# Hybrid decoder block on 8 cores: four idle float32 products at the start, the first 512 gate and up columns with the rows stationary, norm weights and own rows fetched one by one

## The chip, the cores and the metric

The kernel runs on the 8 NeuronCores of one Trainium2 chip, as one program on all of them. Cores 0 to 3 are one die, 4 to 7 the other. Each core has TensorE (matrix products, with a queue of weight loads beside it), VectorE, ScalarE, GpSimd and SyncE (here used for DMA issue alone). The metric is the device time in microseconds of the slowest core; lower is better. A matrix product has a stationary operand, loaded first, and a moving one.

## The reference

One layer (DEPTH is 1) over x of 2048 x 1024, float32, with 256 memory rows. rmsnorm divides a row by the root of its mean square and multiplies by a weight. A mixer of causal pooling and an mLSTM of 4 heads, an output projection; cross-attention of 4 heads into the memory; a gated feed-forward part. Each is added to x after a second rmsnorm.

```python
mix = jnp.concatenate([pool_out, m_out], axis=-1) @ w_out[l]
x = x + rmsnorm(mix, g_mix_post[l])
h = rmsnorm(x, g_xattn_pre[l])
mem_n = rmsnorm(mem, g_mem[l])
x = x + rmsnorm(cross_attention(h, mem_n, wq_x[l], wk_x[l], wv_x[l], wo_x[l]), g_xattn_post[l])
h = rmsnorm(x, g_ffn_pre[l])
x = x + rmsnorm(swiglu(h, w_gate[l], w_up[l], w_down[l]), g_ffn_post[l])
# swiglu: (silu(xn @ wg) * (xn @ wu)) @ wd,  D_FF = 2816
```

## The kernel before

**Split.** Each core owns 256 rows of x (OWN, two tiles of 128, tile 0 and tile 1) and computes the mLSTM state of all rows before them itself. Every large product is done with float32r parts: a value is split in a high part (ScalarE, `advance` at L940, copy at L951 or L949) and a low part (VectorE, `advance` at L1290, difference at L1301 or L1297), and `three` (L411 to L415) multiplies high by high, high by low and low by high.

**Stream of weights.** STREAM lists the weights in units of 128 x 1024 (512 KB). SyncE loads unit n into one of four raw buffers once the low part of unit n-4 is done (L322 to L327), in order. ScalarE and VectorE split units in the order of their own programs, where calls of `advance` and `post(p)` ("all units up to p of POST") stand between the other work. A unit goes to one of eight slots (POST_SLOTS: 0 to 3 are `w_slots`, 4 to 7 `v_slots`) that the unit eight places before has left; `used` counts the units that TensorE is through with, and `need` (L369) makes ScalarE wait for it. In POST, units 12 to 15 are the first memory keys (MK_A), 16 to 23 w_out (OUT_U), 44 to 51 w_o of the attention (WO_U), and from 52 on (FF_U) the feed-forward part: gate and up panel j of 128 columns, and after each pair w_down of the panel before (`ffn_order`, L59).

**Start.** `first_values` (L451) multiplies 4 row tiles by the first value weights as the halves arrive: 48 products for the first slice pair, then full steps.

**Middle.** After the pooling mixer, TensorE (L701 on) computes scores, memory panel 0, `outputs(0)` and `outputs(1)` (L717 to L721, they need the scores' weights that VectorE writes at L1572), memory panels 1 to 3 (24 products each) and then shares of w_out (`share`, L730). VectorE goes through `post(13)`, the product with q_in (L1568), the weights (L1572), `post(17)`, and the norm of the heads (L1606 to L1627). GpSimd issues the fetches of two norm weights, each broadcast to 128 partitions (512 KB), after `s_done`, and of the core's own rows (x_own, 1 MB) after `n_done` (L355 to L360). The weights are read first at L1596, the rows at L1605.

**Into the feed-forward part.** `share(1, ...)` multiplies by w_o; tile 0's four parts end before tile 1's. ScalarE and VectorE form statistics and the next input of a tile (`sub_layer`, L1207 and L1686), TensorE turns it (`turn_rows`, L746: 8 transposes into PSUM), ScalarE takes the high part (`split_rows`) and VectorE the low (`low_rows`) into `turned`. TensorE runs four idle products (L870 to L872) between the last share and `turn_rows(1, 1)`, then gate panel 0 (`gate_high_first`). In the feed-forward part the weight panel is stationary and both tiles' 256 rows move (`ps` gets hidden columns on partitions, rows along the free dimension), so `silu(gate) * up` (L1782 to L1791) is already the stationary operand that `down` (L876) wants. The factor of the row norm (rx) is spread over partitions by `spread_rx` (L738) and multiplied in there.

## Time and profile before

| | us |
|---|---|
| median of 3 runs (602.7 to 619.8) | 604.1 |
| the profiled execution's own time | 603.11 |
| its span, slowest core (3) | 601.3 |
| its spans, cores 0 to 7 | 596.3, 599.4, 596.2, 601.3, 600.4, 598.3, 600.0, 597.6 |
| TensorE busy in the span | 585.0 |
| VectorE busy | 421.7 |
| ScalarE busy | 298.8 |
| 512 KB of w_out, median from issue to landing | 8.3 |
| 512 KB of w_gate, the same | 3.9 |

The profile is of one execution. "Span" is from the first to the last instruction of a core; the execution's own time is a little longer. A busy TensorE is not one at its peak: products are pipelined, and what one costs in a stream is the distance between two starts, not its own duration. "Waits" name the engine and line that ended an idle time. The granted clock is a share of 2.4 GHz. Times within a core are counted from that core's start, and the eight cores are not in step.

### The profile page before, as it was taken

How to read it: one execution, taken by the hardware profiler on the slowest of the kernel's cores; microseconds unless marked ns; L12 is line 12 of the kernel's file. 1: busy time of each engine (PE TensorE's matmuls, PEld its weight loads, DVE VectorE, ACT ScalarE, POOL GpSimd, SP SyncE). 2: the span in 40 equal slices, each digit the busy share in tenths (PEclk: the TensorE clock that was granted, in tenths of full speed). 3: DMA queues.
4: the chain of work that ended last, by engine and by line, in shares of the span. 5: the costliest groups of instructions: out<-in, count | busy, mean ns of one | idle time of the engine just before them, and what ended most of it. 6: DMA issues, size and time to landing. Idle time of an engine off the chain costs nothing.

```text
span 601.3 us, 9891 instructions; the slowest of 8 cores (596.2 to 601.3 us)
## 1 busy us (share of the span) xinstructions
PE 585.0 (97%) x3924; PEld 536.0 (89%) x3924; DVE 421.7 (70%) x709; ACT 298.8 (50%) x504; POOL 8.1 (1%) x24
## 2 busy tenths in 40 slices
PE   5999999999999999999999999999999999999995
PEld 5988998998899889888789988879999999999994
DVE  3759857656735699985898786778766656665565
ACT  5583742453353255564465564557444443444333
POOL 1000000000000001000000000000000000000000
PEclk9999999999999999999899999999999999999998
DMA  7834120022011115539556634523665564545511
GB/s 218 237 111 141 37 88 17 2 71 71 0 71 36 37 36 159 165 108 281 173 169 216 219 114 167 179 102 125 214 207 210 192 210 179 188 164 205 198 49 70
DMA packets 23053, 81.72 MB, mean 136 GB/s; under 512 B 2720, under 2 KB 2720, under 8 KB 23008
## 3 DMA queue, kind: packets, MB, share of 16 engines
q1 hardware_dynamic: 21600, 76.59, 38.6%
q0 software_dynamic: 1264, 4.46, 2.6%
q8 instruction: 31, 0.51, 0.3%
q14 instruction: 14, 0.11, 0.1%
q10 hardware_dynamic: 144, 0.05, 0.0%
HBM read 80.04 MB, written 1.05 MB: 135 GB/s over the span
## 4 chain that ended last, share of the span: by engine, by line
PE 89%; DVE 5%; DMA 3%; ACT 2%; issue 1%; SPq 0%; DVEq 0%; ACTq 0%
PE ps L413 22%; PE ps L414 22%; PE ps L415 22%; PE ps L424 7%; PE ps L425 7%; PE ps L522 2%; DMA raw<-in_w_out 2%; DMA raw<-in_x 1%; PE ps L508 1%; DVE conv L1429 1%; PE ps L552 1%; PE ps L538 1%; PE ps L871 1%; PE ps L752 1%; DVE conv L1497 0%
## 5 line engine op out<-in xcount | busy, mean ns | idle before, releaser
L1301 DVE TENSOR_TENSOR v_slots<-raw,v_slots 128x1024 fp32r<-128x1024 f32 (+1 forms) x59 | 70.8, 1223 | 25.1 <-ACT v_slots L951 24.9
L1301 DVE TENSOR_TENSOR w_slots<-raw,w_slots 128x1024 fp32r<-128x1024 f32 x58 | 69.5, 1222 | 23.4 <-ACT w_slots L951 23.3
L951 ACT ACTIVATE v_slots<-raw 128x1024 fp32r<-128x1024 f32 (+1 forms) x59 | 60.2, 1051 | 1.8 <-DMA raw<-in_w_v 1.6
L951 ACT ACTIVATE w_slots<-raw 128x1024 fp32r<-128x1024 f32 x58 | 59.4, 1051 | 2.8 <-DMA raw<-in_wq 2.5
L413 PE MATMUL ps<-turned,w_slots 128*128 128x256 f32 x208 | 58.9, 283 | 0.0
L415 PE MATMUL ps<-turned,w_slots 128*128 128x256 f32 x208 | 58.8, 283 | 0.0
L414 PE MATMUL ps<-turned,w_slots 128*128 128x256 f32 x208 | 58.8, 283 | 0.0
L414 PE MATMUL ps<-turned,v_slots 128*128 128x256 f32 x200 | 56.0, 280 | 0.0
L415 PE MATMUL ps<-turned,v_slots 128*128 128x256 f32 x200 | 56.0, 280 | 0.0
L413 PE MATMUL ps<-turned,v_slots 128*128 128x256 f32 x200 | 55.9, 280 | 0.0
L424 PE MATMUL ps<-v_slots,late_slots 128*128 128x264 f32 x192 | 46.9, 287 | 0.0
L425 PE MATMUL ps<-v_slots,late_slots 128*128 128x256 f32 x192 | 46.5, 281 | 0.0
L413 PEld LDWEIGHTS ps<-turned,w_slots 128*128 128x128 f32 x208 | 39.8, 192 | 0.4
L414 PEld LDWEIGHTS ps<-turned,w_slots 128*128 128x128 f32 x208 | 39.8, 192 | 0.4
L415 PEld LDWEIGHTS ps<-turned,w_slots 128*128 128x128 f32 x208 | 39.9, 192 | 0.0
L414 PEld LDWEIGHTS ps<-turned,v_slots 128*128 128x128 f32 x200 | 37.6, 188 | 0.4
L413 PEld LDWEIGHTS ps<-turned,v_slots 128*128 128x128 f32 x200 | 37.5, 188 | 0.4
L415 PEld LDWEIGHTS ps<-turned,v_slots 128*128 128x128 f32 x200 | 37.9, 190 | 0.0
L1429 DVE SCALAR_TENSOR_TENSOR conv<-u,columns,conv 128x512 f32<-128x512 f32 x48 | 36.1, 752 | 2.1 <-ACT conv L1025 0.5
L424 PEld LDWEIGHTS ps<-v_slots,late_slots 128*128 128x128 f32 x192 | 36.2, 188 | 0.1
L425 PEld LDWEIGHTS ps<-v_slots,late_slots 128*128 128x128 f32 x192 | 36.2, 188 | 0.1
L413 PE MATMUL ps<-late_slots,w_slots 128*128 128x512 f32 (+1 forms) x96 | 35.4, 369 | 0.0
(335 smaller groups left out, 1541.3 us busy)
## 6 DMA issues: line engine op xcount, KB each, us to landing
raw<-in_w_gate SPq DMA_DIRECT2D x22, 512.0 KB, 3.9
raw<-in_w_up SPq DMA_DIRECT2D x22, 512.0 KB, 4.1
raw<-in_w_down SPq DMA_DIRECT2D x22, 512.0 KB, 3.6
raw<-in_x SPq DMA_DIRECT2D x15, 512.0 KB, 3.9
raw<-in_wk SPq DMA_DIRECT2D x8, 512.0 KB, 3.6
raw<-in_w_out SPq DMA_DIRECT2D x8, 512.0 KB, 8.3
raw<-in_wq SPq DMA_DIRECT2D x8, 512.0 KB, 4.5
raw<-in_wv SPq DMA_DIRECT2D x8, 512.0 KB, 4.7
```

The costliest lines, as they stand in the source:

```text
L413: nc.tensor.matmul(out, w[0], x[0], start=start, stop=False)
L414: nc.tensor.matmul(out, w[0], x[1], start=False, stop=False)
L415: return nc.tensor.matmul(out, w[1], x[0], start=False, stop=stop)
L424: nc.tensor.matmul(ps[:, bank, 0:VA], x[xl], w[wl][:, 0:VA], start=begin, stop=end)
L425: ins = nc.tensor.matmul(ps[:, bank + 1, 0:VW - VA], x[xl], w[wl][:, VA:VW], start=begin, stop=end)
L508: ins = nc.tensor.transpose(ps[:, bank, h * P:(h + 1) * P], k_t[:, h, i * P:(i + 1) * P], ident[:])
L522: ins = nc.tensor.matmul(out, kn[:, i % 2, h], vn[:, v_slot(n), h], start=i == 0 and h % 2 == 0, stop=i == tiles - 1 and h % 2 == 1)
L538: ins = nc.tensor.matmul(ps[:, ss_bank(n), at:at + 1], square_space[:, 0, i * P:(i + 1) * P], ones[:], start=n > 0, stop=n > 0)
L552: ins = nc.tensor.matmul(ps[:, M1, i * P:(i + 1) * P], col.to_broadcast([P, P]), ident[:], start=True, stop=True)
L951: ins = nc.scalar.activation(hi, data, ACT.Copy)
L1301: ins = nc.vector.tensor_tensor(lo, data, hi.bitcast(F32), ALU.subtract)
L1429: ins = nc.vector.scalar_tensor_tensor(to, tap(c), taps[:, panel, c:c + 1], to, ALU.mult, ALU.add)
```

## The change

Three things.

1. At the very start TensorE multiplies four times a 128 x 256 block of zeros (`state`) by the identity in float32, once the identity is written.
2. Fetches and VectorE's order. The fetch of g_mix_post waits for memory panel 0, that of g_xattn_pre for panel 1, that of x_own for panel 3. VectorE splits one memory unit less before q_in and the weights (`post(12)`), and the other after them (`post(13)`).
3. The first ROWS = 4 gate panels and then the first 4 up panels stand next to each other in the order of units, in `w_slots` and `v_slots`. TensorE multiplies them with a row tile stationary and the panels moving: for tile 0 two panels (256 columns) at a time, for tile 1 all four (512 columns). The result has rows on partitions, so rx is a factor by partition; silu(gate) times up is formed as 128 rows x 512 and turned back by 4 transposes a tile (`turn_act`). The four idle products before `turn_rows(1, 1)` go, tile 0 is multiplied before tile 1 is turned, and `gate_high_first` goes. Each w_down panel comes later: panel 0 after pair 4, panels 1 and 2 after pair 5, then n after pair n + 3, and the last three at the end. `spread_rx(1)` writes bank 0. In ScalarE's and VectorE's `sub_layer(1)`, more units are split, in another order.

```diff
@@ -56,14 +56,22 @@
 POST_UNITS = FF_U + 3 * FF
 
 
+ROWS = 4
+
+
+def downs_after(j):
+
+    if j < ROWS + 2:
+        return ((0,), (1, 2))[j - ROWS]
+    return (j - 3,)
+
+
 def ffn_order():
 
-    order = []
-    for j in range(FF):
-        order += [("w_gate", j), ("w_up", j)]
-        if j:
-            order.append(("w_down", j - 1))
-    return order + [("w_down", FF - 1)]
+    order = [(name, j) for name in ("w_gate", "w_up") for j in range(ROWS)]
+    for j in range(ROWS, FF):
+        order += [("w_gate", j), ("w_up", j)] + [("w_down", n) for n in downs_after(j)]
+    return order + [("w_down", n) for n in range(FF - 3, FF)]
 
 
...
-        RX_BANK = 0, M0
+        RX_BANK = 0, 0
+        ROW_BANK = {"w_gate": (M0, M1), "w_up": (2, 3)}
+        row_slots = {"w_gate": w_slots, "w_up": v_slots}
+        ACT_BANK = 4, 5
+        end_rows = FF_AT["w_gate", ROWS]
...
             g.wait_ge(s_done, HEADS)
             for a, name in ((0, "g_mix_post"), (1, "g_xattn_pre")):
+                g.wait_ge(used, MK_A + 1 + a)
                 g.dma_start(gain[:, a], t[name].partition_broadcast(P)).then_inc(ld_gain[a], 16)
 
             g.wait_ge(n_done, TT)
+            g.wait_ge(used, MK_A + 4)
             g.dma_start(x_own, t["x_own"].rearrange("i p n -> p i n")).then_inc(ld_own, 16)
 
...
+            pe.wait_ge(consts, 6)
+            for _ in range(4):
+                nc.tensor.matmul(ps[:, M1, 0:OWN], ident[:], state[:].rearrange("p h e -> p (h e)")[:, 0:OWN],
+                                 start=True, stop=True)
             pe.wait_ge(consts, 7)
             first_values()
             for h in range(HEADS):
@@ -867,68 +888,93 @@
...
-            for _ in range(4):
-                nc.tensor.matmul(ps[:, H_BANK[1][1]], ident[:], state[:].rearrange("p h e -> p (h e)")[:, 0:BANK],
-                                 start=True, stop=True)
+
+            def row_terms(name, j, n, i, terms, ks=range(KT)):
+
+                at = slice(j * P, (j + n) * P)
+                out = ps[:, ROW_BANK[name][i], at].rearrange("p (j n) -> p j n", j=n)
+                for k in ks:
+                    for x_low, w_low in terms:
+                        first, last = k == 0 and (x_low, w_low) == (0, 0), k == KT - 1 and (x_low, w_low) == CLOSING[n, name, i]
+                        ins = nc.tensor.matmul(out, turned[:, x_low, k, token(i)],
+                                               row_slots[name][:, j:j + n, w_low, k * P:(k + 1) * P], start=first, stop=last)
+                return ins
+
+            HALF, FULL = ROWS // 2, ROWS
+            HIGH, LOW_X, LOW_W, THREE = ((0, 0), (0, 1)), ((1, 0),), ((0, 1),), ((0, 0), (0, 1), (1, 0))
+            CLOSING = {(HALF, "w_gate", 0): (0, 1), (FULL, "w_gate", 1): (1, 0),
+                       (HALF, "w_up", 0): (1, 0), (FULL, "w_up", 1): (1, 0)}
+            first_half, second_half = range(KT // 2), range(KT // 2, KT)
+
+            pe.wait_ge(x_ready, 2 * TT + 2)
+            ready(POST_AT + FF_AT["w_gate", HALF - 1])
+            for n, ks in enumerate((first_half, second_half)):
+                pe.wait_ge(h_hi, 5 + n)
+                row_terms("w_gate", 0, HALF, 0, ((0, 0),), ks)
+            pe.wait_ge(h_lo, 6)
+            row_terms("w_gate", 0, HALF, 0, LOW_X)
+            row_terms("w_gate", 0, HALF, 0, LOW_W)
+            pe.wait_ge(hi_ready, POST_AT + FF_AT["w_gate", ROWS - 1] - 1)
+            row_terms("w_gate", HALF, HALF, 0, ((0, 0), (1, 0)))
             turn_rows(1, 1)
-
+            ready(POST_AT + FF_AT["w_gate", ROWS - 1])
+            row_terms("w_gate", HALF, HALF, 0, LOW_W).then_inc(rows_half, 1)
+            for n, ks in enumerate((first_half, second_half)):
+                pe.wait_ge(h_hi, 7 + n)
+                row_terms("w_gate", 0, FULL, 1, HIGH, ks)
+            pe.wait_ge(h_lo, 8)
+            row_terms("w_gate", 0, FULL, 1, LOW_X).then_inc(used, ROWS)
+            for j in (0, HALF):
+                ready(POST_AT + FF_AT["w_up", j + HALF - 1])
+                ins = row_terms("w_up", j, HALF, 0, THREE)
+            ins.then_inc(rows_half, 1)
+            spread_rx(1)
+            row_terms("w_up", 0, FULL, 1, THREE).then_inc(used, ROWS)
+
+            def turn_act(i):
+
+                pe.wait_ge(rows_hidden, i + 1)
+                for e in range(ROWS):
+                    ins = nc.tensor.transpose(ps[:, ACT_BANK[i], e * P:(e + 1) * P], row_hidden[i][:, e * P:(e + 1) * P],
+                                              ident[:])
+                ins.then_inc(rows_act, 1)
 
             def down(j, i, half):
 
                 p = FF_AT["w_down", j]
                 ready(POST_AT + p)
-                pe.wait_ge(act_ready, j + 1)
+                pe.wait_ge(act_ready, max(j - 1, TT))
                 if j == 0:
 
                     pe.wait_ge(rx_out, 2)
                 return three(ps[:, Y_BANK[2][i] + half], [a[:, j % ACT_BUFS, token(i)] for a in (act_hi, act_lo)],
                              [slot(post_slot(p), low)[:, half_of(half)] for low in range(2)], j == 0, j == FF - 1)
 
...
             LATE = FF - ACT_BUFS
...
                 for e, name in enumerate(("w_gate", "w_up")):
                     p = FF_AT[name, j]
                     ready(POST_AT + p)
-                    if p == FF_U:
-                        ins = gate_high_first(post_slot(p), ps[:, 2, 0:OWN])
-                    for k in range(KT if p > FF_U else 0):
+                    if j < ROWS + 1:
+                        turn_act(e)
+                    for k in range(KT):
                         ins = three(ps[:, 2 + 2 * (j % 2) + e, 0:OWN], panel_w(post_slot(p), k),
                                     [turned[:, low, k] for low in range(2)], k == 0, k == KT - 1)
                     ins.then_inc(used, 1)
-                    if p == FF_U + 1:
-                        spread_rx(1)
-                if 0 < j <= LATE:
-                    for i in range(TT):
+                for n in downs_after(j):
+                    for i in range(TT if n < LATE else 1):
                         for half in range(2):
-                            ins = down(j - 1, i, half)
+                            ins = down(n, i, half)
                     ins.then_inc(used, 1)
...
+            for n in range(FF - 3, FF - 1):
+                down(n, 0, 0)
+                down(n, 0, 1).then_inc(used, 1)
             down(FF - 1, 0, 0).then_inc(y_done, 1)
             down(FF - 1, 0, 1).then_inc(y_done, 1)
             for half in range(2):
-                for j in range(LATE + 1, FF):
+                for j in range(LATE, FF):
                     ins = down(j, 1, half)
                 ins.then_inc(y_done, 1)
 
...
-                post(end + (1 if s else 3))
+                post(end + (2 if s else 3))
                 split_rows(s, 0)
...
+                    post(end + 5)
+                    split_rows(s, 1)
+                    post(end + 6)
                     x_stats(s, 0)
-                    split_rows(s, 1)
-                    post(end + 3)
+                    post(end + 7)
                     x_stats(s, 1)
 
...
+            def silu_rows(i):
+                act.wait_ge(rows_gate, i + 1)
+                nc.scalar.activation(row_silu[i], row_silu[i], ACT.Silu).then_inc(rows_silu, 1)
+
+            def high_act(i):
+                act.wait_ge(rows_act, i + 1)
+                nc.scalar.activation(act_hi[:, :, token(i)], ps[:, ACT_BANK[i]].rearrange("p (e n) -> p e n", e=ROWS),
+                                     ACT.Copy).then_inc(act_hi_ready, 1)
+
+            silu_rows(0)
+            silu_rows(1)
+            post(end_rows)
             keep_rx(1)
-            for j in range(FF):
+            post(end_rows + 2)
+            high_act(0)
+            post(end_rows + 3)
+            high_act(1)
+            for j in range(ROWS, FF):
                 e, gate, up = j % 2, FF_AT["w_gate", j], FF_AT["w_up", j]
...
-            post(13)
+            post(12)
             nc.vector.scalar_tensor_tensor(q_in, q_in, DH ** -0.5, q_t, ALU.mult, ALU.mult).then_inc(q_in_ready, 1)
             for h in range(HEADS):
                 dve.wait_ge(s_done, h + 1)
                 dve.wait_ge(probs_ready, h // 2 + 1)
                 nc.vector.scalar_tensor_tensor(weights[:, h], ps[:, h, 0:PAIR], DH ** -0.5, probs[:, h],
                                                ALU.mult, ALU.mult).then_inc(weights_own, 1)
+            post(13)
 
...
-                post(end + (1 if s else 3))
+                post(end + (2 if s else 3))
                 low_rows(s, 0, 0)
                 low_rows(s, 0, 1)
...
-                scale_y(s, 1, 0, post_gain)
                 if s:
+                    post(end + 3)
                     low_rows(s, 1, 0)
                     low_rows(s, 1, 1)
+                    post(end + 6)
+                scale_y(s, 1, 0, post_gain)
                 own.after(scale_y(s, 1, 1, post_gain))
                 residual(s, 1)
+                if s:
+                    post(end + 7)
                 input_rms(s, 0)
-                post(end + 2)
                 input_rms(s, 1)
-                post(end + 3)
 
...
+            def gate_rows(i):
+
+                dve.wait_ge(rows_half, 1) if i == 0 else dve.wait_ge(used, FF_AT["w_gate", ROWS - 1] + 1)
+                dve.wait_ge(rx_ready, TT + i + 1)
+                nc.vector.tensor_scalar(row_silu[i], ps[:, ROW_BANK["w_gate"][i]], row_stat[:, X_STAT[1], i, 5:6], None,
+                                        ALU.mult).then_inc(rows_gate, 1)
+
+            def hidden_rows(i):
+
+                dve.wait_ge(rows_half, 2) if i == 0 else dve.wait_ge(used, FF_AT["w_up", ROWS - 1] + 1)
+                dve.wait_ge(rows_silu, i + 1)
+                nc.vector.scalar_tensor_tensor(row_hidden[i], ps[:, ROW_BANK["w_up"][i]],
+                                               row_stat[:, X_STAT[1], i, 5:6], row_silu[i], ALU.mult,
+                                               ALU.mult).then_inc(rows_hidden, 1)
+
+            def low_act(i):
+                dve.wait_ge(act_hi_ready, i + 1)
+                nc.vector.tensor_tensor(act_lo[:, :, token(i)],
+                                        ps[:, ACT_BANK[i]].rearrange("p (e n) -> p e n", e=ROWS),
+                                        act_hi[:, :, token(i)].bitcast(F32), ALU.subtract).then_inc(act_ready, 1)
+
+            gate_rows(0)
+            gate_rows(1)
+            post(end_rows)
+            hidden_rows(0)
+            post(end_rows + 2)
+            hidden_rows(1)
+            low_act(0)
+            post(end_rows + 3)
+            low_act(1)
             dve.wait_ge(rx_out, 2)
...
```

In the loop over the later panels j = 4 to 21 ScalarE, VectorE and TensorE do as before, with their counts shifted by ROWS.

## Rows read from the trace of the kernel before

**Rows 1.** page, part 1: busy us (share of the span) x instructions

```profile
PE 585.0 (97%) x3924; PEld 536.0 (89%) x3924; DVE 421.7 (70%) x709; ACT 298.8 (50%) x504; POOL 8.1 (1%) x24
```

**Rows 2.** spans of the cores: us, first to last instruction, granted clock

```profile
core 3: 601.3 us, clock 0.994
core 4: 600.4 us, clock 0.998
...
core 6: 600.0 us, clock 0.998
```

**Rows 3.** waits of TensorE, core 3, whole span: us, times, longest

```profile
PE ps L413 <- DVE v_slots L1297: 1.9, 1, 1.9
PE ps L424 <- DVE x_slots L1297: 0.8, 1, 0.8
PE ps L717 <- DVE late L1572: 0.5, 1, 0.5
```

**Rows 4.** the same waits on core 4

```profile
PE ps L413 <- DVE v_slots L1297: 1.7, 1, 1.7
```

**Rows 5.** the same waits on core 6

```profile
PE ps L448 <- ACT x_slots L972: 8.1, 1, 8.1
```

**Rows 6.** chain of work, core 3, 262 to 300: start us, us

```profile
265.70 11.14 DMA raw<-in_w_out
```

**Rows 7.** core 3, TensorE by stretch: us, busy (x matmuls), clock, DMA, GB/s

```profile
286.80:290.40 3.60, 3.60 (x9) 0.53 0.63 196
```

**Rows 8.** core 3, TensorE, 512 moving columns: first and last of 25

```profile
385.80 0.39 PE L413 MATMUL ps<-v_slots,turned 128*128 128x512 f32 x1
...
391.35 0.40 PE L413 MATMUL ps<-w_slots,turned 128*128 128x512 f32 x1
```

**Rows 9.** core 3, timeline of TensorE where the feed-forward part begins

```profile
403.34 3.59 PE L871 MATMUL ps<-state,ident 128*128 128x512 f32 x8
406.77 1.17 PE L752 MATMUL ps<-ident,kn 128*128 128x128 f32 x8
408.15 2.15 PE L893 MATMUL ps<-turned,w_slots 128*128 128x256 f32 x16 [0.21 <-ACT turned L1199]
```

**Rows 10.** core 6, TensorE by stretch, columns as in Rows 7

```profile
8.10:13.90 5.80, 5.80 (x27) 1.00 0.93 311
14.00:16.40 2.40, 2.40 (x22) 1.00 0.81 227
```

**Rows 11.** core 6, timeline of VectorE at the start: start us, us

```profile
13.26 1.42 DVE L1297 SCALAR_TENSOR_TENSOR x_slots<-raw,columns,x_slots 128x512 fp32r<-128x512 f32 x2 [0.30 <-ACT x_slots L949]
```

**Rows 12.** core 3, timeline of GpSimd: its DMA issues

```profile
265.61 0.54 POOL L357 DMA_DIRECT2D k_t<-in_g_mix_post  x1 [37.37 <-PE ps L707]
...
273.75 0.70 POOL L360 DMA_DIRECT2D vn<-in_x_own  x1 [7.08 <-PE ps L721]
```

**Rows 13.** core 3, DMA queues, 268 to 272: q0 GpSimd's, q1 SyncE's

```profile
q0 software_dynamic: 125, 0.50, 57.6%
q1 hardware_dynamic: 69, 0.27, 26.6%
```

**Rows 14.** core 3, timeline of VectorE from the weights' scores on

```profile
263.32 2.35 DVE L1301 TENSOR_TENSOR w_slots<-raw,w_slots 128x1024 fp32r<-128x1024 f32 x2
...
266.72 1.95 DVE L1572 SCALAR_TENSOR_TENSOR late<-ps,vn 128x384 f32<-128x384 f32 x4
...
285.47 2.48 DVE L1297 SCALAR_TENSOR_TENSOR v_slots<-raw,columns,v_slots 128x1024 fp32r<-128x1024 f32 x2
```

**Rows 15.** core 3, TensorE, 256 moving columns: first and last of 47

```profile
414.54 0.28 PE L414 MATMUL ps<-turned,w_slots 128*128 128x256 f32 x1
...
420.05 0.28 PE L415 MATMUL ps<-turned,w_slots 128*128 128x256 f32 x1
```

**Rows 16.** core 3, timeline of VectorE: second row tile, split and residual

```profile
408.04 1.29 DVE L1683 TENSOR_TENSOR turned<-ps,turned 128x512 fp32r<-128x512 f32 x2
...
409.96 1.42 DVE L1672 SCALAR_TENSOR_TENSOR vn<-late,row_stat,vn 128x512 f32<-128x512 f32 x2
```

56 lines of the change are left out of this document (20 added, 36 removed).

## Prediction, made before the changed kernel ran

> **What bounds the kernel now.** I read the page first. TensorE is busy 97% of the span [rows 1], so only its matrix work, its few waits and its clock can move the time. The spans by core come next, because the time is that of the slowest: core 3 has 601.3 us, core 4 has 600.4, core 6 has 600.0 [rows 2]. The waits of TensorE by core then tell why. Past its start, core 3 waits 1.9 us for a low half in v_slots, 0.8 us for x_slots and 0.5 us at L717 [rows 3]; core 4 has the long wait too (1.7) [rows 4]; core 6 does not, but starts only at 8.1 us [rows 5]. The chain of waits names what is behind the long one: the second slice of w_out needs 11.14 us from issue to landing [rows 6]. After that wait the clock fell: nine 512-column products filled 3.60 us at a granted 0.53 [rows 7], the 1.2 GHz level, where later such products come every 0.231 us, (391.35 - 385.80)/24 [rows 8]. That costs 3.60 - 9 x 0.231 = 1.5 us more. So the stall is worth 1.9 + 1.5 = 3.4 us on core 3, and nothing on core 6.
>
> **Part 1, four idle products first.** They wait only for ident, so they run from about 2.2 us, while TensorE waits for data anyhow. A 512-column float32 product took (406.77 - 403.34)/4 = 0.86 us at full clock [rows 9]. Half the columns at half the clock is the same 0.86, so four end near 5.6 us and delay nothing where the data come at 6 us or later. Can they raise the clock early? On core 6 the first products come every 5.80/27 = 0.215 us, the next every 0.11 to 0.12 [rows 10]; the clock column reads 1.00 in both, but the spacing is that of 1.2 GHz and then 2.4. Bound from above: with full clock from 8.1 us, its first 48 products end at 8.1 + 48 x 0.12 = 13.9 instead of 8.1 + 27 x 0.215 + 21 x 0.12 = 16.4, and the next wait is for a low half finished at 13.26 + 1.42 = 14.7 [rows 11]: a gain of 1.7 us. But there TensorE would stand idle from 5.6 to 8.1, 2.5 us, and 1.9 us of idleness was followed by the lower level on core 3 [rows 3, 7]. On core 3 itself TensorE already waits 0.8 us for x_slots [rows 3]: finishing earlier only lengthens that wait, and at 1.9 us or more may drop the clock, at 1.5 us. Bounds -1.7 to +1.5. I take 0, nearest to the rows of core 3, the only ones that show a clock after a pause.
>
> **Part 2, fetches spread.** Before, both weight rows are issued at 265.61 and just after, x_own at 273.75 [rows 12]. In the four microseconds from 268 they moved 0.50 MB against 0.27 MB of w_out [rows 13]. After, g_mix_post waits for memory panel 0 (TensorE leaves it near 268.0), g_xattn_pre for panel 1, x_own for panel 3 (near 281.5). VectorE's order moves too: only one low half comes ahead of the product with q_in and the four L1572, instead of two. The pair took 2.35, one takes 1.2 [rows 14], so the scores' weights are ready 1.2 us earlier and the 0.5 us wait at L717 [rows 3] vanishes on every core: -0.5. Its price: low half 13 ends where the four L1572 ended, at 266.72 + 1.95 = 268.7, instead of 265.7, and on it waits, in SyncE's queue with every later slice behind it, the issue of the second w_out slice, 3.0 us later than at 265.70 [rows 6, 14]. From that landing to the first low half TensorE needs I count 286.7 - 276.8 = 9.9 us (two pieces of 2.48 from 285.47, the first done at 286.7) [rows 6, 14]; TensorE, which got there at 286.8 - 1.9 = 284.9 [rows 3, 7], arrives at 284.4. So there is no wait if the slice lands within 284.4 - 9.9 - 268.7 = 5.8 us. With two competitors it took 11.14, the upper bound. The lower is 0.52 MB alone at the 0.77 MB in 4 us that both queues moved [rows 13], 2.7 us. One competitor of equal size doubles that to 5.4; I take 5 to 7, so a wait of 0 to 1.2 us, shorter than the one that cost the clock. Core 3 gains 2.2 to 3.4 by it and falls behind core 6. A landing of x_own from 281.5 on has until VectorE reads it near 298, 16 us against 11.14 for a slower case. The slowest core is then core 6: 600.0 - 0.5, so part 2 is worth 601.3 - 599.5 = 1.8.
>
> **Part 3, 512 gate and up columns with the rows stationary.** Removed: four idle products, 403.34 to 406.77 = 3.43 us, and the pause between the end of the transposes (406.77 + 0.87) and the first gate product at 408.15 = 0.51 us [rows 9]. In their place tile 0, whose rows are long split, is multiplied at once. Added: eight transposes of the products, 0.87 us as the eight at L752 (406.77 to about 407.64) [rows 9]. Of the 192 products of 256 columns, at (420.05 - 414.54)/46 = 0.120 us [rows 15], 96 stay and 96 become 48 of 512 columns at 0.231 [rows 8]: 96 x 0.120 - 48 x 0.231 = 0.4 us less. Sum: -3.43 - 0.51 - 0.4 + 0.87 = -3.5. Float32 activations on ScalarE and two more 512-column operations on VectorE replace four narrower ones and lie beside it.
>
> Whether it runs without a stall hangs on VectorE. I lay the sequence from 403.34: tile 0 of gates 40 products (4.8 us), transposes 0.87, 8 products, tile 1 24 x 0.231 = 5.55, so the up product starts at 403.34 + 4.8 + 0.87 + 0.96 + 5.55 = 415.5 and its third panel is wanted at 415.5 + 2.9 = 418.4. The transposes end near 409.0; now they end at 407.64 and VectorE has split tile 1 at 408.04 + 1.29 = 409.3 [rows 9, 16], so it will have at 410.7. Then it has four low halves of 1.2 us [rows 14], the residual of 1.42 and a scaling over the same 1024 columns, about as long [rows 16]: 410.7 + 4.7 + 1.4 + 1.4 = 418.2. Hardly any slack. I take no wait; up to 1 us is in the range. The row scale comes behind it, two short chains near 419.7, and is wanted at 421.2, after 24 more products. Later panels find their slots free when TensorE reports the four gate panels at 415.5; the down products trail their panels by three instead of one, which loosens their waits. The last cover, down products of tile 1, grows from 18 to 24 products beside the unchanged output work of tile 0; the last products' followers set the end as now, so 0 there.
>
> By the Trainium skill ("TensorE: Matmul & The Clock Gate", Back-to-back issue gap) a sustained stream of 512-column products is spaced 131 ns. By that figure the 48 wide products would save 4.8 us more; the products here stand 231 ns apart [rows 8], and the measurement decides.
>
> **Sum.** Span 601.3 - 1.8 - 3.5 - 0 = 596.0; the profiled execution's own time was 603.11, so 1.8 lie around the span: 597.8. The median of the runs, 604.1, lies 1.0 above that execution; I forecast 598, a gain of 5 us or 0.9%.
>
> **Rivals.**
> A. The rows stage stalls: the second pair of up panels or the row scale is late. For it: VectorE's 0.2 us of slack, and the ScalarE statistics that stand between. Against: neither engine has other work there, and the up products can wait a little without a fall of the clock. A wait of 2 us gives 600; with a clock drop 601.5.
> B. The w_out wait stays as it is on some core. For it: the slice is issued 3.0 us later. Against: half the rival bytes. Then 601.3 - 0.5 - 3.5 + 1.8 = 599.1.
> C. The idle products do raise the clock for the late starter: core 6 comes to 600.0 - 0.5 - 3.5 - 1.7 = 594.3, and core 3 with 601.3 - 7.4 + 1.2 = 595.1 leads: 597. Against: 2.5 us idle in between.
> D. Slower than before: the second w_out slice takes as long as now, though issued later. It costs (L - 5.8) + 1.5 where it cost 3.4. All gains on core 3 are 0.5 + 3.5 + 3.4 = 7.4, so it decides from L = 7.4 - 1.5 + 5.8 = 11.7 us on; at L = 13 the time is 603.1 + 1.3 = 604.4. For it: 11.14 was seen [rows 6]. Against: that was with both rows in flight [rows 12, 13].
> E. Wide products overlap far more than narrow ones: at the narrow ones' 0.120 each [rows 15] the 48 would save 48 x 0.111 = 5.3 us more, 592.5. Against: 24 steps at 0.231 [rows 8]. The skill's figure quoted above points the same way.
>
> **Chances.** Forecast 0.50 (own range 596.5 to 599.3), A 0.17, B 0.13, C 0.10, D 0.05, E 0.01, the rest unnamed. The range 595.5 to 602 leaves out D, E and half the rest. Two per cent, about what a measurement of this kernel tells from no change, is 12 us: faster than 592 needs E and C together or something unnamed, 0.03; slower than 616 needs D at twice its threshold or something unnamed, 0.04; within, 0.93.
>
> **What would show it.** Part 3: no idle products at 403, first row product within 0.5 us of the last w_o product, no wait of TensorE for v_slots before the second up pair; total first-512 stage 3.5 us shorter on every core. Part 2: L717 without a wait; w_out's second slice landing in 5 to 7 us; no core with a wait of 1.5 us at w_out's third slice. Part 1: on late starters 0.215 us spacing unchanged after the start. Wrong if VectorE's queue shows gate or up units finished after 418.4, if the row products come slower than 0.231 us, or if a clock fall follows a wait in either stage.

## The result, and the profile after

The changed kernel takes 599.66 us (median of five runs, 598.72 to 599.96). Its ratio to the kernel before, run beside it, is 0.9936 (95% interval 0.9914 to 0.9957): 0.6% faster. Five more runs on another chip gave 0.9958 (0.9943 to 0.9973). The forecast was 598.0, a gain of 0.9%. The time lies in the wide range of 595.5 to 602, but 0.4 us above the forecast's own, 596.5 to 599.3: the gain was taken too large, 0.9% against 0.4 to 0.6%. The profiled execution took 599.66 us as well, with a span of 597.8. (All times and ratios below are of executions in which no die ran at a lower clock; own_behind_3 and _4, waits_idle, waits_again, behind_timed and behind_idle had too few of these for a ratio, and in the traces of the last four one die or both are at a lower clock.)

The page of the kernel after, its busy row:

```profile
PE 583.5 (98%) x3884; PEld 533.8 (89%) x3884; DVE 419.0 (70%) x699; ACT 297.4 (50%) x500; POOL 8.1 (1%) x24
```

TensorE is still the bound [rows 1]. The spans by core, to be laid beside [rows 2]:

```profile
core 0: 597.8 us, clock 0.996
core 1: 593.4 us, clock 0.998
...
core 3: 593.5 us, clock 0.997
core 4: 596.4 us, clock 0.994
...
core 6: 595.9 us, clock 0.998
```

Core 3 went from 601.3 to 593.5, but core 0, one of the fastest before at 596.3, is now the slowest at 597.8. So the time is set by losses that differ from core to core, and they have to be told apart by stage. I cut every core's span at the first start of six products, which both programs have: S up to the first sum of squares (L538 before, L555 after); M from there to the first output product (L717, L738); V to the first transpose of gated rows (L727, L748); W, the w_out products, to the transposes of tile 0 (L752, L773); X, memory keys, w_q, scores and memory values, to the transposed probabilities (L837, L858); F to the last product. S in us, the others as difference to the undisturbed length before (M 241.32, V 18.70, W 16.17, X 57.06, F 230.18):

```
             S      M     V     W     X     F    span
before 0   26.10  0.01  0.06  0.00 -0.01  0.00  596.3
before 3   27.33  0.08  3.83  0.04 -0.01  0.01  601.3
before 4   26.99  0.00  1.98  0.00  1.14 -0.01  600.4
before 6   28.76  0.06  0.06  0.00  0.93  0.00  600.0
after  0   29.03 -0.64 -0.04  2.89 -0.01 -3.44  597.8
after  2   29.89 -0.64 -0.04  1.28 -0.01 -3.44  597.1
after  3   26.74 -0.63 -0.04  0.84 -0.01 -3.44  593.5
after  4   27.62 -0.63 -0.04  2.61 -0.01 -3.44  596.4
after  6   27.64 -0.65 -0.04  1.07  1.27 -3.44  595.9
```

Three things stand in it. F, the stage of part 3, is shorter by 3.44 us on every core. M and V are shorter by 0.74 together (the wait at L717), and core 3's 3.83 in V is gone. But W, which lost nothing before, now loses 0.8 to 2.9 us on seven of eight cores. S moves both ways, from 26.1 to 29.0 on core 0 and from 28.8 to 27.6 on core 6.

F first, core 0 after, TensorE's timeline without the w_o, w_q and panel products:

```profile
403.31 4.94 PE L899 MATMUL ps<-w_slots,turned 128*128 128x256 f32 x40
408.09 1.03 PE L773 MATMUL ps<-ident,kn 128*128 128x128 f32 x8
408.88 6.66 PE L899 MATMUL ps<-w_slots,turned 128*128 128x256 f32 x32
415.37 5.85 PE L899 MATMUL ps<-v_slots,turned 128*128 128x256 f32 x48
421.06 0.61 PE L764 MATMUL ps<-ident,row_stat 128*128 128x128 f32 x4
421.43 5.87 PE L899 MATMUL ps<-v_slots,turned 128*128 128x512 f32 x24
427.13 0.60 PE L938 MATMUL ps<-ident,late 128*128 128x128 f32 x4
```

No gap, and row products begin where the idle products stood [rows 9]; of the 32 from 408.88 eight are of 256 columns, so the 24 wide ones come (415.37 - 408.88 - 8 x 0.12)/24 = 0.230 us apart. VectorE, core 0, in the same stretch:

```profile
410.56 3.49 DVE L1364 TENSOR_TENSOR v_slots<-raw,v_slots 128x1024 fp32r<-128x1024 f32 x3
413.96 1.28 DVE L1719 TENSOR_TENSOR late<-ps,k_t 128x512 f32<-128x512 f32 x2
415.28 1.41 DVE L1736 SCALAR_TENSOR_TENSOR vn<-late,row_stat,vn 128x512 f32<-128x512 f32 x2
416.61 1.22 DVE L1364 TENSOR_TENSOR v_slots<-raw,v_slots 128x1024 fp32r<-128x1024 f32 x1
```

The last up panel is split at 416.61 + 1.22 = 417.8, and the products with it start at 415.37 + 24 x 0.12 = 418.3.

Then W. TensorE's waits on core 0 (us in total, times, longest):

```profile
PE ps L441 <- DVE x_slots L1360: 3.0, 1, 3.0
PE ps L430 <- DVE w_slots L1360: 2.4, 2, 1.7
```

GpSimd's issues on core 0, from the timeline:

```profile
270.43 0.53 POOL L373 DMA_DIRECT2D k_t<-in_g_mix_post  x1 [40.49 <-PE ps L432]
277.51 0.54 POOL L373 DMA_DIRECT2D k_t<-in_g_xattn_pre  x1 [6.54 <-PE ps L432]
283.55 0.71 POOL L377 DMA_DIRECT2D vn<-in_x_own  x1 [5.50 <-PE ps L432]
```

And ScalarE's conversion of the seventh and eighth slice of w_out:

```profile
294.16 2.38 ACT L995 ACTIVATE w_slots<-raw,columns 128x1024 fp32r<-128x1024 f32 x2 [3.03 <-DMA raw<-in_w_out]
```

The seventh slice is issued at 285.23, 1.7 us behind x_own, and lands 8.9 us later, at 294.1; ScalarE stands 3.03 us for it, TensorE 2.4. The DMA queues of core 0 from 284 to 294 us (packets, MB, share of the 16 engines):

```profile
q0 software_dynamic: 318, 1.17, 45.2%
q1 hardware_dynamic: 385, 1.39, 44.4%
```

1.17 MB of GpSimd's queue, mostly x_own, move beside 1.39 MB of SyncE's.

### The profile page after: what moved, and what is told of

It reads as the page before. It is cut to its first block, busy times and chain, and to the rows that moved or that the text cites. A ratio compares the mean times of both kernels' runs of the same rounds, so it can differ in the third digit from the quotient of the medians.

```text
span 597.8 us, 9790 instructions; the slowest of 8 cores (593.4 to 597.8 us)
## 1 busy us (share of the span) xinstructions
PE 583.5 (98%) x3884; PEld 533.8 (89%) x3884; DVE 419.0 (70%) x699; ACT 297.4 (50%) x500; POOL 8.1 (1%) x24
## 4 chain that ended last, share of the span: by engine, by line
PE 87%; DVE 5%; DMA 4%; ACT 2%; issue 1%; SPq 0%; DVEq 0%; ACTq 0%
PE ps L430 21%; PE ps L432 21%; PE ps L431 20%; PE ps L441 8%; PE ps L442 7%; PE ps L899 4%; DMA raw<-in_w_out 2%; PE ps L539 2%; DMA raw<-in_x 2%; PE ps L525 1%; DVE conv L1492 1%; PE ps L569 1%; PE ps L773 1%; PE ps L555 1%; DVE conv L1560 0%
## 5 line engine op out<-in xcount | busy, mean ns | idle before, releaser
L430 PE MATMUL ps<-turned,w_slots 128*128 128x256 f32 x184 | 52.2, 284 | 0.0
L432 PE MATMUL ps<-turned,w_slots 128*128 128x256 f32 x184 | 52.1, 283 | 0.0
L431 PE MATMUL ps<-turned,w_slots 128*128 128x256 f32 x184 | 52.0, 283 | 0.0
L431 PE MATMUL ps<-turned,v_slots 128*128 128x256 f32 x168 | 47.1, 280 | 0.0
L432 PE MATMUL ps<-turned,v_slots 128*128 128x256 f32 x168 | 47.1, 280 | 0.0
L430 PE MATMUL ps<-turned,v_slots 128*128 128x256 f32 x168 | 47.0, 280 | 0.0
L431 PEld LDWEIGHTS ps<-turned,w_slots 128*128 128x128 f32 x184 | 35.3, 192 | 0.4
L430 PEld LDWEIGHTS ps<-turned,w_slots 128*128 128x128 f32 x184 | 35.2, 192 | 0.4
L430 PE MATMUL ps<-late_slots,w_slots 128*128 128x512 f32 (+1 forms) x96 | 35.4, 369 | 0.0
L432 PEld LDWEIGHTS ps<-turned,w_slots 128*128 128x128 f32 x184 | 35.3, 192 | 0.0
L432 PE MATMUL ps<-late_slots,w_slots 128*128 128x512 f32 (+1 forms) x96 | 34.2, 356 | 0.0
L431 PE MATMUL ps<-late_slots,w_slots 128*128 128x512 f32 (+1 forms) x96 | 34.1, 355 | 0.0
L1062 ACT ACTIVATE k_t<-conv 128x512 f32<-128x512 f32 x16 | 10.1, 632 | 47.3 <-DVE conv L1492 47.3
```

The lines of the kernel that those rows point to most:

```text
L430: nc.tensor.matmul(out, w[0], x[0], start=start, stop=False)
L431: nc.tensor.matmul(out, w[0], x[1], start=False, stop=False)
L432: return nc.tensor.matmul(out, w[1], x[0], start=False, stop=stop)
L1062: nc.scalar.activation(k_t[:, h], conv[:, n % 2], ACT.Silu).then_inc(silu_done, 1)
```

## The experiments

Eighteen more runs followed: both kernels again, and edits of them. waits_again repeats waits_only, behind_timed repeats own_behind_3; before_again, own_small, before_less_four and ffn_plus_four ran once each, for their traces. What the expectations call "behind L717" or "from the L717 products" is W, "from the scores to L717" is V, and "behind the scores" counts from the first L717 product. The table counts, of the eight cores of each profiled execution, those that lose over 0.5 us in V and in W, with the largest loss; F is the median of the cores.

```
                parts kept                      V: cores, max  W: cores, max   F     ratio [95%]
before          -                               3, 3.8         0               0
before_again    -                               0              0               0
after           1, 2, 3                         0              7, 2.9        -3.44   0.9936 [0.9914, 0.9957]
after_again     1, 2, 3                         0              5, 2.2        -3.44   0.9958 [0.9943, 0.9973]
no_idle         2, 3                            1, 0.6         4, 2.1        -3.44   0.9947 [0.9932, 0.9962]
own_early       1, 2 less x_own's wait, 3       0              5, 2.4        -3.44   0.9940 [0.9921, 0.9960]
ffn_only        3                               0              0             -3.44   0.9932 [0.9916, 0.9947]
order_only      3, VectorE's order of 2         7, 5.2         0             -3.44   1.0011 [0.9998, 1.0024]
waits_only      3, fetch waits of 2             0              0             -3.44   0.9944 [0.9929, 0.9958]
own_first       2 with x_own first, 3           0              3, 1.7        -3.44   0.9939 [0.9925, 0.9954]
fetch_packed    2 with x_own, rows at once, 3   0              5, 2.4        -3.44   0.9947 [0.9934, 0.9960]
own_small       2 with 1/8 of x_own, 3          0              0             -3.44
own_behind_3    2 with x_own behind, 3          0              0             -3.44
own_behind_4    2 with x_own further behind, 3  0              0             -3.44
```

**The change again, and without its idle products.** after_again is unchanged. no_idle:

```diff
-            pe.wait_ge(consts, 6)
-            for _ in range(4):
-                nc.tensor.matmul(ps[:, M1, 0:OWN], ident[:], state[:].rearrange("p h e -> p (h e)")[:, 0:OWN],
-                                 start=True, stop=True)
             pe.wait_ge(consts, 7)
             first_values()
```

> The changed kernel once more, unchanged, as the measure for the runs beside it. If the losses seen in its first trace belong to the kernel, then (a) cores 0 and 2 again reach the first sum of squares (32 products of value 0) 3 to 4 us later than in the kernel before, after a wait of 2.5 us or more for x_slots with the products behind it at twice their spacing, and (b) seven of eight cores again wait 0.7 to 2.9 us for the sixth and seventh slice of w_out. If they are accidents of one execution, the cores that show them change. Time 599 to 600 us, 0.9936 of the kernel before.

> The changed kernel without its four idle products at the start. Theory: the idle products bring the clock up early, the first products then outrun the transfers of x, TensorE waits 2.5 to 3.0 us for x_slots, and on cores 0 and 2 the clock falls behind that wait. Without them the start takes what it took in the kernel before on each core (26.0 to 28.8 us to the first sum of squares), cores 0 and 2 gain 3 to 4 us, and the slowest core becomes one that starts late, near 597.0 us of span: 0.8 us or 0.1% faster than the changed kernel. Rival 1: the idle products do nothing and the late starts of cores 0 and 2 come from the transfers alone: same stage times as in the changed kernel on these cores. Rival 2: they help the late starters more than they cost: 1 us slower than the changed kernel.

before_again is the kernel before, for a second trace:

> The kernel before once more, with a profile, to see which of its losses stay. If the 1.9 us wait for the third slice of w_out on core 3, and the 1.5 us of lower clock behind it, are a property of the kernel, they show again on one or two cores (the stage from the scores to L717 takes 20 us or more there instead of 18.8) and the slowest core has 600 to 601 us. If they were an accident of the one execution, all cores have 18.8 there, and the slowest core is the one whose first products started last: 26.0 to 28.8 us to the first sum of squares on the different cores, 599 to 600 us of span.

In after_again cores 0 and 2 had S of 27.47 and 27.34, so their 29.0 and 29.9 belonged to one execution; core 6 was late instead (28.98, behind a wait of 2.7 us for x_slots). The losses in W came back, on five cores. The late starts of my theory are not tied to a core: no_idle has its latest S (28.6) on core 3, and 598.78 us against 599.41 lies inside both intervals. The mean of S over the cores is the better measure: 27.6 to 28.0 in five traces with idle products, 27.1 to 28.1 in fifteen without. So no effect of the idle products on the start is to be seen on average. Why not, core 0 of the kernel after shows in stretches of its start (busy time and number of products, granted clock, DMA share, GB/s):

```profile
6.15:11.90 5.75, 5.75 (x48) 1.00 0.94 281
11.90:16.40 4.50, 1.49 (x12) 0.98 0.97 269
16.40:19.80 3.40, 3.40 (x18) 0.52 0.91 221
```

The first 48 products do come at 0.12 us each, where [rows 10] show 27 slow ones on another core. But the DMA engines are 94 to 97% busy: TensorE then waits 3.0 us for x_slots, and behind the wait 18 products take 3.40 us at a granted 0.52. What the clock gave, the transfers of x took back. On late starters it gave nothing. Of the first 48 products, those 0.19 to 0.25 us behind the one before number 11 to 27 on every core of the fifteen traces without idle products. In the five with them they number 1 to 10 on the 27 cores that start before 6.8 us, but 13 to 26 on twelve of the 13 that start later.

**One part at a time.** own_early is the changed kernel without the wait ahead of x_own:

```diff
             g.wait_ge(n_done, TT)
-            g.wait_ge(used, MK_A + 4)
```

ffn_only is the kernel before with part 3 alone. order_only is ffn_only with VectorE's new order:

```diff
-            post(13)
+            post(12)
             nc.vector.scalar_tensor_tensor(q_in, q_in, DH ** -0.5, q_t, ALU.mult, ALU.mult).then_inc(q_in_ready, 1)
...
                                                ALU.mult, ALU.mult).then_inc(weights_own, 1)
+            post(13)
```

waits_only is ffn_only with the fetch waits:

```diff
             for a, name in ((0, "g_mix_post"), (1, "g_xattn_pre")):
+                g.wait_ge(used, MK_A + 1 + a)
...
             g.wait_ge(n_done, TT)
+            g.wait_ge(used, MK_A + 4)
```

> The changed kernel with x_own fetched as soon as its place is free and the second weight row is issued (near 277.5 us instead of 283.5). Theory: x_own, 1 MB issued at 283.5, shares the queues with the slices six to eight of w_out, and TensorE waits up to 2.9 us for them; fetched 6 us earlier it lies beside slices for which there is room, the stage from the L717 products to the panels of w_q falls from 17.0 to 19.1 us back to 16.2, and the slowest core gains 1.3 to 2.9 us: 595.9 us of span where the changed kernel has 597.8. Rival: the cause is that the low half of unit 13, and with it every issue of a slice from the second on, comes 3 us later than before; then the wait for slices six and seven stays as it is and the time is the same. Second rival: the stall comes back at the third slice, as before the change, 1 to 2 us on one or two cores.

> The kernel before with the third part of the change alone: the first 512 gate and up columns with the rows stationary; no idle products at the start, the weight rows and x_own fetched as before, VectorE's low half 13 where it was. By the stage times of the two traces this part takes 3.44 us from every core (from the first product at the second block of memory panels to the last product: 230.18 us before, 226.74 after). Theory: additive, so 3.4 us or 0.6% faster than the kernel before, with the old wait for the third slice of w_out still there on one or two cores. Rival: its gain depends on where the rest leaves the cores, and less than 2.5 or more than 4.5 us show.

> The changed kernel without the idle products and with all three fetches as before (both weight rows in one go near 265.6 us, x_own near 273.7), so that of the second part only VectorE's order is left: low half 13 behind the scores' weights. Theory: the waits for the sixth to eighth slice of w_out come from x_own, of which 1.05 to 1.32 MB still move between 284 and 296 us where they show, and 0.02 to 0.41 MB where not. Then this kernel has no wait there (the stage from the L717 products to the pooled products 16.2 us on all cores), keeps the 0.64 us in front of it, and is 0.6 us faster than the kernel with the third part alone, 595.8 us of span. Rival: the later low half 13, which holds back the second slice by 3 us, is the cause: then the stage is 17 to 19 us long on half the cores or more, and the kernel is 1 to 2 us slower than the one with the third part alone.

> The reverse: the changed kernel without the idle products and with VectorE's old order (low half 13 ahead of the product with q_in), the three fetches spread as in the change. Theory (x_own in flight beside the last slices): the stage behind the L717 products stays 17 to 19 us long on five or more cores, the 0.64 us in front of it are not won, and the time is 1 to 2 us above the kernel with the third part alone. Rival (the held-back second slice): the stage is 16.2 us on all cores and the time is that of the third part alone.

ffn_only is additive to 0.1 us: F -3.44 on all cores, nothing else, and 0.9932, against 0.9958 for the whole change on the same chip; all its five runs (597.34 to 598.61) lie below all five of the whole change (598.86 to 600.71). So parts 1 and 2 together cost about 1.1 us. own_early brought x_own 5.5 us forward, right behind the second weight row, and W still lost up to 2.4 on five cores: the theory failed in this form. Counted from S + 241.32, where the kernel before starts its first output product, x_own is issued at 7.7 us; it then takes 10.5 to 16.8 us and is still in flight when the seventh slice is issued at 13.3 to 15.0. order_only is the surprise. GpSimd's issues on its core 6:

```profile
266.04 0.53 POOL L372 DMA_DIRECT2D k_t<-in_g_mix_post  x1 [37.36 <-PE ps L722]
266.56 0.53 POOL L372 DMA_DIRECT2D k_t<-in_g_xattn_pre  x1
273.38 0.71 POOL L375 DMA_DIRECT2D vn<-in_x_own  x1 [6.29 <-PE ps L736]
```

ScalarE's wait there for the second slice:

```profile
277.98 1.15 ACT L989 ACTIVATE v_slots<-raw,columns 128x1024 fp32r<-128x1024 f32 x1 [6.34 <-DMA raw<-in_w_out]
```

TensorE's wait for the third:

```profile
PE ps L428 <- DVE v_slots L1354: 3.4, 1, 3.4
```

And the stretch behind that wait:

```profile
288.20:292.30 4.10, 4.10 (x12) 0.58 0.69 226
```

Held back by 3 us, the second slice is issued behind both weight rows, and lands near 277.9 (median over the cores 7.2 us behind its issue, at most 8.9). TensorE waits 3.4 us for the low half of the third, and twelve products then fill 4.10 us at a granted 0.58: 5.2 us lost on this core, 0.8 to 5.2 on seven. The clock fell on two of the seven, cores 2 and 6; core 1 waits 3.3 us at the same place and goes on at full clock:

```profile
289.00:293.00 4.00, 4.00 (x22) 1.00 0.60 196
```

That is the situation of rival D, and with it all of part 3's gain is gone: 1.0011. waits_only is clean in both stages. So neither half of part 2 makes the wait in W alone. What the kernels that lose there share is a fetch of GpSimd's that is issued ahead of the seventh slice and lands long behind that issue: by 6.3 to 8.2 us at the median of the cores, against 4.1 at most in those of the table that lose nothing. With x_own fetched late, this takes the held-back slice as well. The issues tell why. The chain of slices hangs on the second one: the sixth needs the place that the second leaves, and the seventh is issued 7.4 us behind the sixth in each of these kernels. From S + 241.32, the seventh is issued at 12.7 us in waits_only and at 13.9 in no_idle (medians of the cores); x_own is issued at 14.0 in the one and 13.2 in the other. With the old order the slice goes ahead of x_own, with the new one behind it.

**Where x_own goes.** Three other places and one size, all with VectorE's new order and no idle products. own_first:

```diff
+            g.wait_ge(n_done, TT)
+            g.dma_start(x_own, t["x_own"].rearrange("i p n -> p i n")).then_inc(ld_own, 16)
             for a, name in ((0, "g_mix_post"), (1, "g_xattn_pre")):
-                g.wait_ge(used, MK_A + 1 + a)
+                g.wait_ge(used, MK_A + 2 + 2 * a)
```

fetch_packed has MK_A + 2 there for both rows. own_small:

```diff
-            g.dma_start(x_own, t["x_own"].rearrange("i p n -> p i n")).then_inc(ld_own, 16)
+            g.dma_start(x_own[:, :, 0:P], t["x_own"].rearrange("i p n -> p i n")[:, :, 0:P]).then_inc(ld_own, 16)
```

own_behind_3, and own_behind_4 with OUT_U + 4:

```diff
-            g.wait_ge(used, MK_A + 4)
+            g.wait_ge(*split_done(POST_AT + OUT_U + 3))
```

> The changed kernel without the idle products and with the fetches in another order: x_own first, as soon as its place is free (near 272 us), the weight rows behind it, waiting for panels 1 and 3 of the memory keys. By the theory that x_own is what collides with the last slices, its 1 MB is then through by 284 and the stage behind L717 takes 16.2 to 16.5 us; the smaller rows (0.5 MB each) are in flight near 276 to 292 and cost 0 to 1. Span 596 us or 0.3 us less than the changed kernel without idle products. If the bytes of any fetch do it, it is as slow as that kernel; if the third slice of w_out is hit instead, one or two cores wait 1 to 2 us before L717.

> The changed kernel without the idle products, with x_own fetched first (about 5 us behind the scores) and both weight rows together behind it, waiting for memory panel 1 alone, so that all 2 MB are issued between the issues of the third to fifth and of the seventh slice of w_out. Theory: a slice of w_out lands late when it is issued while fetches of the other queue are in flight; at the 0.3 MB per us that both queues move, 2 MB issued 5 to 9 us behind the scores are through by 13, when the seventh slice is issued. Then neither stage waits, the 0.64 us ahead of the scores are kept, and the slowest core has 594.5 to 595.5 us: 0.6 us less than the kernel with spread fetches and VectorE's old order. Rival: 2 MB at once delay the third to sixth slice so far that the issues of the seventh and eighth, which wait for the low halves of the third and fourth, move back too: 1 to 3 us of wait in the stage behind L717 on most cores.

> The changed kernel without the idle products, and of x_own only the first 128 of 1024 columns are fetched, at the same point (0.13 MB for 1 MB; the other columns of the residual rows are left out and hold old data). Theory: the bytes of x_own beside the seventh and eighth slice make the wait there; without them the stage from L717 to the pooled products takes 16.2 us on all cores, where the same kernel with the whole x_own had 17.2 to 18.2 on three and the changed kernel 17.0 to 19.1 on seven. Rival: the late issue of the seventh slice, which follows from the held-back second one, is enough by itself: 0.5 to 2 us of wait remain on three cores or more.

> The changed kernel without the idle products, with x_own issued when the low half of the fourth slice of w_out is done, that is together with the eighth slice and 1.2 us behind the seventh (near 15.2 us behind the scores instead of 13.6). Theory: a slice issued ahead of x_own lands within 6 us as in the kernel with spread fetches and the old order; the seventh is then in time, the eighth shares the queues and is at most 1 us late. The stage behind L717 takes 16.2 to 17.2 us on all cores. Rival: what counts is that x_own is in flight at all before the eighth slice has landed: 1 to 2 us of wait on three cores or more, as now.

> The same with x_own issued when the low half of the fifth slice is done, near 17.4 us behind the scores, together with the ninth transfer (a panel of wk). Theory: seventh and eighth slice are ahead by 3.5 and 2.2 us and land in time; x_own needs 8.5 us and is there at 26, just when VectorE reads it (26 to 28 us behind the scores): no wait in the stage behind L717 on any core, the 0.64 us ahead of the scores kept, 0.1% less than the kernel with spread fetches and the old order. Rival: x_own comes too late for the residual, and VectorE and then TensorE wait 1 to 2 us at the rows of w_q.

With an eighth of its bytes at the same point, no core loses anything in W, and the seventh slice, issued as late (13.8), lands in a median of 5.0 us instead of 7.2 in no_idle: it is x_own's bytes. own_first still loses up to 1.7 on three cores: there the second weight row, issued at 12.9, takes x_own's part. fetch_packed loses up to 2.4 on five: of its 2 MB the last weight row lands at 19 to 24 us, not by 13. own_behind_3 issues x_own just behind the eighth slice. GpSimd on core 0:

```profile
283.12 0.71 POOL L377 DMA_DIRECT2D vn<-in_x_own  x1 [7.26 <-DVE v_slots L1356]
```

ScalarE's conversions of the sixth, then of the seventh and eighth slice:

```profile
287.31 1.15 ACT L991 ACTIVATE w_slots<-raw,columns 128x1024 fp32r<-128x1024 f32 x1
...
288.83 2.19 ACT L991 ACTIVATE w_slots<-raw,columns 128x1024 fp32r<-128x1024 f32 x2
```

x_own is as large and, from S + 241.32, 1.7 us later than in the kernel after (15.0 against 13.2), but the seventh slice went ahead of it at 281.38, and nobody waits: W is clean on all eight cores, the 0.74 us of M and V are kept. Its runs took 597.19, 597.56 and 598.22 us, beside one of the kernel before of 601.38; three runs don't separate it from ffn_only. own_behind_4 is clean in W too, and loses 1.1 to 2.0 us in X on four cores. These are the four on which VectorE waits for x_own itself, 1.2 to 2.1 us; on the other four it doesn't. VectorE on core 2:

```profile
298.85 2.36 DVE L1665 TENSOR_TENSOR late<-vn,k_t 128x1024 f32<-128x1024 f32 x2 [2.08 <-DMA vn<-in_x_own]
```

That is the rival of its expectation: issued 2.9 us behind the eighth slice, x_own comes too late for its own reader. On core 1 of own_behind_3 VectorE waits 1.4 us for it too, and X loses 1.3.

By the Trainium skill ("DMA: Bandwidth & Descriptors", Issuing engines are not separate DMA queues) transfers started by different engines run on the same 16 DMA engines and interleave. The runs agree: a slice on SyncE's queue takes 8.9 us beside 1.17 MB of GpSimd's, and SyncE's transfers between 284 and 296 us took 4.2 and 4.4 us at the median on core 5 of ffn_only, beside 0.02 MB.

**The parts of part 3.** before_less_four deletes the four idle products at L870 from the kernel before; ffn_plus_four puts them back ahead of the row products.

> The kernel before without the four idle products of L870, and nothing in their place: TensorE stands still for about 3.9 us until the rows of tile 1 are split. Theory: their 3.43 us covered a wait for the chain from the last w_o product to the split rows, so the stage from the w_o products to the end stays at 230.2 us if the clock holds, and grows by 1 to 2 us if the clock falls behind a wait of this length, as it did behind 1.9 us on core 3. Rival: the idle products themselves held up the transposes, and without them the stage is 1 to 3 us shorter: then most of the third part's gain could be had by deleting them.

> The kernel with the third part alone, and the four idle products put back ahead of the first row products. Theory: TensorE is the bound through the whole stage, so they cost their full 3.43 us and the stage is 230.2 us again, as before the change; the wide products and the eight transposes then come out even (0.51 + 0.4 - 0.87 = 0.04 us). Rival: VectorE sets the pace behind the first row products; then the four cost less than 3 us, because a wait for the up panels or the row scale shrinks by the rest.

ffn_plus_four has F at 0.00 on all eight cores: the four products cost their whole 3.44 us, and the rest of part 3 comes out even, as the sum had it (0.51 + 0.4 - 0.87 = 0.04). TensorE's timeline on core 0, the four in front (two records each):

```profile
399.96 3.60 PE L904 MATMUL ps<-state,ident 128*128 128x512 f32 x8
403.00 5.35 PE L893 MATMUL ps<-w_slots,turned 128*128 128x256 f32 x40
408.19 1.04 PE L767 MATMUL ps<-ident,kn 128*128 128x128 f32 x8
```

before_less_four shows what those four were for. TensorE's wait on core 1:

```profile
PE ps L752 <- DVE kn L1660: 3.1, 1, 3.1
```

The stretch behind it:

```profile
407.20:410.80 3.60, 3.53 (x17) 0.53 0.02 5
```

TensorE waits 3.1 us for VectorE's rows instead, and the clock falls to 0.53: F is 0.9 to 2.2 us longer, and both happen on all eight cores. The idle products kept the clock and gave nothing else; only work in their place turns their time into gain.

**Two pairs for the idle products.** waits_idle and waits_again differ in them alone, behind_timed and behind_idle too.

> The changed kernel with VectorE's old order alone (low half 13 ahead of the product with q_in), idle products and spread fetches kept. Against the same kernel without idle products: theory, no difference beyond 0.15%; the mean over the cores of the time to the first sum of squares stays at 27.4 to 27.9 us with and without them, because the transfers of x set the start. Rival: with the middle stage clean, the late starters count, and an earlier clock gives them 1 us: 0.2% faster.

> The kernel with the third part and the spread fetches, without idle products and with VectorE's old order, once more, as the measure for the runs beside it. Theory: 0.9944 of the kernel before again, and no core with a wait in either of the two stages around L717.

> The changed kernel without the idle products and with x_own issued together with the eighth slice of w_out (as own_behind_3), for its time. Theory: third part -3.44 us, 0.74 us around the scores, nothing given back: 4.2 us or 0.7% below the kernel before, ratio 0.993, about 0.1% below the kernels with the old order. Rival: its clean trace was luck, the wait comes back in other executions, and the ratio is 0.9945 or more.

> The changed kernel as it is, idle products included, with x_own's wait alone changed, so that it is issued together with the eighth slice of w_out. Against the kernel beside it, which lacks the idle products: theory, no difference beyond 0.15%, and the mean over the cores of the time to the first sum of squares 27.4 to 28.0 us in both. Rival: with no other loss left the late starters gain by an earlier clock: 0.2% faster. Second rival: cores on which the clock falls behind a wait of 2.5 us or more for x_slots make it 0.2% slower.

None of the four has a ratio, so own_behind_3 has no confirmed one either. Their means of S are 27.60 and 28.01 with idle products, 28.07 and 27.11 without, over all cores: no sign of an effect. Their traces answer one rival, though, that the clean trace of own_behind_3 was luck: in behind_timed and behind_idle, with x_own at the same place, the seventh slice lands in at most 5.7 us, and TensorE waits for nothing between 268 and 312 us on any of the 16 cores. (V and W are longer there, but by the clock and not by a wait.)

## Why the prediction was right or wrong

**What bounds the kernel.** Right that only TensorE's work, waits and clock count. Too much weight lay on one execution: the 3.8 us that core 3 lost in V are not a fixed property. before_again shows V clean on eight cores and a slowest core of 600.0; in five traces with the old fetches and the old order 6 of 40 cores lost over 0.5 us there. So there was less to win than 601.3 - 599.5. The start of the sum was high as well: it began at 603.11 us, and 36 later runs of the kernel before, on three chips, have medians of 601.7 to 602.1.

**Part 1**, taken as 0: right, and for both reasons given. Where the data come early, an earlier finish lengthens the wait for x_slots (at 3.0 us the clock falls). Where they come late, the wide spacing stays on twelve of 13 cores. The clock does have a price there: cores 3 and 2 of after_again start within 0.04 us of each other, have 26 and 14 slow products and an S of 28.4 and 27.3; the idle products only don't reach it. Rival C falls.

**Part 2**, taken as -1.8: this is the step that failed. The first half held: L717's wait went (M and V -0.74, forecast -0.5), and V is clean: the second slice landed in a median of 4.2 us, at most 5.2, where 5 to 7 was taken. The limit was put too high: by the traces with the new order V starts to lose at a landing of 5.2 us, not of 5.8 (5.8 lost 0.6 us on core 6 of no_idle, 8.7 lost 3.5 on core 1 of order_only). What failed is the sentence that x_own "has until VectorE reads it near 298". I weighed its deadline against its own reader, and not its bytes against the slices of w_out issued behind it, the seventh and eighth. They lost 0.8 to 2.9 us on seven cores, 2.9 on the slowest. No rival named it: B had the wait at the third slice, at a similar price. Part 2 as a whole costs 0.5 to 0.9 us (598.78 against 598.28 us, 0.9947 against 0.9932, intervals that overlap) where it was to bring 1.8.

**D**, the second slice late, is a true mechanism that the fetch waits hold off: order_only is it, with landings of 7.2 us at the median, above the limit of 5.8 from [rows 6, 14], and on two cores the clock's fall on top.

**Part 3**, -3.5: right in sum (-3.44 within 0.1 on 94 of 96 cores in twelve traces) and by terms. VectorE's last up panel was forecast at 418.2 with its products at 418.4, and was done at 417.8; rival A falls. Wide products stay at 0.23 us, so E falls, and by the same rows the Trainium skill's 131 ns, quoted in the prediction, does not hold for these products.

**Sum.** The slowest core was taken to be one like core 6, late at the start. It was core 0, which started as late (29.0 against 28.8), lost 2.9 us in W instead of 0.9 in X, gained 0.3 more in M and V, and was 0.2 shorter behind the last product: 596.0 + 0.3 + 2.9 - 0.9 - 0.3 - 0.2 = 597.8, the span measured. So the wait in W, less what X did not lose here, is nearly all of the 1.8 us that the forecast of the span missed by.

## What to carry to other kernels

A fetch that is moved has two deadlines: that of its own reader, and those of all transfers issued behind it while it is in flight. Place it by the issue times of the queue whose data TensorE waits for, just behind the last urgent one rather than ahead of it (here 0.5 us behind was clean for the slices, and 2.9 us behind was too late for its own reader on four cores), and check the order again after any edit that shifts those issues. Take each part of a change alone before crediting it: here one part gave all, one gave nothing, and one took some back. And the longest wait of one trace may be an accident of that execution; a second trace costs little.

## What the runs showed of the hardware

The clock fell behind waits of 3.0, 3.1 and 3.4 us in three different stages (granted 0.52, 0.53, 0.58), and what followed at the lower level, 18, 17 and 12 products, cost another 1.2 to 1.8 us. But the length of the wait does not decide it: in order_only, at one place of the program, the clock fell behind waits of 2.2 and 3.4 us (cores 2 and 6) and stayed at a granted 1.00 behind 2.6 and 3.3 us (cores 5 and 1). So a wait of about 3 us cost between 2.8 and 5.2 us here; what decides which is open. In the first microseconds of the program the granted-clock column reads 1.00 on core 0 and core 1 of the kernel after alike, while the spacing is 0.12 us on the one and 3.55/17 = 0.21 on the other; there the spacing tells the level, not the column. Core 1, a stretch of its start:

```profile
6.80:10.40 3.60, 3.55 (x17) 1.00 0.82 259
```
